# Output product in parts, with head norms, transposes and modulation placed tile by tile around it, in a two-layer hybrid transformer kernel

## The chip, the cores and the metric

The kernel runs on one core of a Trainium2 chip. The metric is the device time of one execution in microseconds. TensorE (PE in the profile), VectorE (DVE), ScalarE (ACT), GpSimd (POOL) and SyncE (SP, which issues the weight transfers) run at the same time and wait for each other through semaphores.

## The reference

A block stack of depth 2 runs over 256 context tokens and 256 latent tokens of width 1024. Per layer:

```
h = x * (1 + mod[1]) + mod[0]                      # per-column modulation
p = h @ w_in                                       # 2608 columns
mix = concat[ head_norm(mLSTM) * sigmoid(gate),    # 256 columns
              window attention,                    # 512 columns
              head_norm(GLA) * silu(gate) ] @ w_out    # 256 columns, then 1024x1024
x = layer_norm(ALPHA * x + mod[2] * mix)
h = x * (1 + mod[4]) + mod[3]
y = swiglu(h)      (layer 0: dense, 2816 hidden)   or  top-2 of 8 experts (layer 1, 3584 hidden)
x = layer_norm(ALPHA * x + mod[5] * y)
```

Layer 0 computes all 512 tokens (four tiles of 128). In layer 1 only the 256 latent tokens (two tiles) go through the output product and the experts.

## The kernel before

Each engine has its own hand-ordered program; what one engine does next is fixed, and counting semaphores (`sm(name)`) join them. Weights come in chunks of 512 columns into `GW`, two slots of 2 MB, by `by_rows` and `gate_up` on SyncE; `DW` takes the down weights. There are eight PSUM banks of 512 fp32 columns.

A layer goes: gate rows and modulated, transposed tokens (`h_context` on ACT for the context half, `h_latent` on DVE), the input product in three passes of high and low halves (L307, L310, L311), mLSTM, attention (L1871 to L1896), GLA (L1919 to L1955), the concat, the output product (L1989), residual and layer norm (L1116 to L1124 on DVE, L833 to L845 on ACT), then the feed-forward stage.

Around the output product the order is this. PE ends `g_values(1)` (L1948, L1955); DVE copies the GLA result of every tile out of PSUM (L1347), centres it per head (`centre`, L1245 to L1249), multiplies by weight and gate (L1355, L1356), waits for ACT's reciprocal roots (L833, L834: Ln, then Exp) and scales mLSTM and GLA columns (L1361). Only then PE transposes the concat (L1980), ACT and DVE copy it to `HT` (L970, L1365), and PE runs the product for all tiles, first column half, then second (L1989). DVE sums tile after tile; when the last is done, ACT forms all roots and normalises all tiles (`normalise`, L844, L845). In layer 0 PE then waits for all four tiles, makes the gate rows of the second norm (`gate_products(1)`, L1736; diagonals by DVE, L1073; copies to `GATE` by ACT, L686), and transposes and modulates (L1747, L691, L696, L1085, L1081). After that ACT and DVE split the first feed-forward weights (`write_hi` L272, `write_lo` L281, `write_down_hi` L981, `write_down_lo` L1396), and DVE clears the sum (L1390).

The dense feed-forward loop (`in_pairs`, 44 steps, one per chunk and tile) is: `up(k+1)` with `turn(k)` (L2024) put in before its last two blocks, then `second(k)` (L2075 to L2080). `turn(k)` waits for `hidden(k)` (DVE L1378), which waits for the silu (ACT L481). The first four steps also do the affine part of the layer norm on DVE (`affine`, L1096, L1097).

ScalarE loads a table set ahead of a function that the loaded set lacks; Ln and Exp alternate between two sets here (L876, L878, L947, L949, L833, L834).

## Time and profile before

| | |
|---|---|
| three runs, median (lowest, highest) | 2644.59 us (2643.35, 2648.85) |
| the profiled execution: its own time, its span | 2639.21 us, 2637.4 us |
| busy in the span | PE 2324.8 us (88%), DVE 1617.1 us (61%), ACT 1222.1 us (46%) |
| chain that ended last | PE 82%, DVE 8%, ACT 4%, DMA 3% |
| granted PE clock, mean | 0.888 |

The table gives totals; the stages differ. Layer 0's mixer ends at about 545 us, its output product runs from 567 to 622 us, the dense feed-forward loop to 1040 us, layer 1's output product from 1411 to 1440 us, and the experts from 1490 to 2611 us. In a timeline row the numbers are start and length in us; in brackets stands the idle time before and what ended it.

### The profile page before, as it was taken

The page shows a single profiled execution, that of the slowest core. Times are in us where ns is not written, and L with a number is a line of the kernel's source. Part 1 is how long each engine was busy: PE and PEld are TensorE (multiplying, and loading weights), DVE is VectorE, ACT ScalarE, POOL GpSimd, SP SyncE. Part 2 cuts the span into 40 slices and gives each one's busy share as a digit, 9 for nine tenths or more (in the row PEclk, how much of TensorE's full clock was granted, in tenths as well). Part 3 has the DMA queues.
Part 4 walks back from the last instruction along what each step waited for, and adds up shares of the span by engine and source line. Part 5 has one row for each costly group of instructions (what it writes and reads, how often), then busy time and mean ns, then how long its engine had stood idle before and what let it go on. Part 6 is the DMA issues. An engine that isn't in the chain of part 4 may idle for free.

```text
span 2637.4 us, 27760 instructions
## 1 busy us (share of the span) xinstructions
PE 2324.8 (88%) x10381; PEld 1800.3 (68%) x10382; DVE 1617.1 (61%) x1758; ACT 1222.1 (46%) x1239; POOL 5.4 (0%) x17
## 2 busy tenths in 40 slices
PE   4698889666999997797976899999999999999995
PEld 1397555532888885695643777888888888888784
DVE  0323355435544444524553698898989888988886
ACT  0311433213222221424321577777777777776673
POOL 0000000000000000000000000000000000000000
PEclk8799579578999999895657799999999999999998
DMA  8522037002222222130001499999999999999894
GB/s 308 206 82 91 0 128 248 8 0 96 66 82 92 95 95 70 42 101 31 1 1 68 143 359 342 367 358 368 355 366 356 369 356 366 357 361 345 316 368 145
DMA packets 241574, 521.41 MB, mean 198 GB/s; under 512 B 11268, under 2 KB 46808, under 8 KB 241368
## 3 DMA queue, kind: packets, MB, share of 16 engines
q1 hardware_dynamic: 237360, 512.14, 54.3%
q10 hardware_dynamic: 4136, 8.22, 0.9%
q8 instruction: 50, 0.82, 0.1%
q14 instruction: 28, 0.23, 0.0%
HBM read 519.27 MB, written 1.05 MB: 197 GB/s over the span
## 4 chain that ended last, share of the span: by engine, by line
PE 82%; DVE 8%; ACT 4%; DMA 3%; issue 1%; SPq 1%; ACTq 1%; DVEq 0%
PE bank L2121 9%; PE bank L2122 9%; PE bank L2123 9%; PE bank L307 6%; PE bank L310 6%; PE bank L311 6%; PE bank L2150 4%; PE bank L2151 4%; PE bank L2152 4%; PE bank L1989 3%; PE bank L1829 2%; DMA GW<-in_w_ada_dram 2%; PE bank L1695 2%; PE bank L2075 2%; PE bank L2079 2%; PE bank L2080 2%
## 5 line engine op out<-in xcount | busy, mean ns | idle before, releaser
L2122 PE MATMUL bank<-GW_hi_lo,SC_hi_lo 128*128 128x512 f32 x1008 | 398.6, 395 | 0.0
L1476 DVE TENSOR_TENSOR GW_hi_lo<-GW,HT_hi_lo 128x2048 fp32r<-128x2048 f32 x126 | 287.8, 2291 | 43.6 <-ACT HT_hi_lo L707 42.6
L311 PE MATMUL bank<-SC_hi_lo,HT_hi_lo 128*128 128x512 f32 (+4 forms) x736 | 274.8, 373 | 0.0
L707 ACT ACTIVATE HT_hi_lo<-GW 128x2048 fp32r<-128x2048 f32 x126 | 241.6, 1920 | 62.7 <-DMA GW<-in_moe_w_gu_dram 61.0
L2122 PEld LDWEIGHTS bank<-GW_hi_lo,SC_hi_lo 128*128 128x128 f32 x1008 | 190.4, 189 | 41.7
L2121 PE MATMUL bank<-HT_hi_lo,SC_hi_lo 128*128 128x512 f32 x504 | 201.3, 399 | 6.4 <-DVE SC_hi_lo L1502 5.5
L2123 PE MATMUL bank<-HT_hi_lo,SC_hi_lo 128*128 128x512 f32 x504 | 200.4, 398 | 0.0
L2151 PE MATMUL bank<-DW_hi_lo,SC_hi_lo 128*128 128x512 f32 x496 | 194.8, 393 | 0.0
L1482 DVE TENSOR_TENSOR DW_hi_lo<-DW,LNR_hi_lo 128x2048 fp32r<-128x2048 f32 x62 | 142.1, 2291 | 27.1 <-ACT LNR_hi_lo L717 25.9
L707 ACT ACTIVATE X_hi_lo<-GW 128x2048 fp32r<-128x2048 f32 x63 | 121.0, 1920 | 80.7 <-DMA GW<-in_moe_w_gu_dram 80.7
L1476 DVE TENSOR_TENSOR GW_hi_lo<-GW,SC_hi_lo 128x2048 fp32r<-128x2048 f32 x63 | 144.4, 2291 | 22.5 <-ACT SC_hi_lo L707 22.3
L1482 DVE TENSOR_TENSOR DW_hi_lo<-DW,SC_hi_lo 128x2048 fp32r<-128x2048 f32 x62 | 142.1, 2292 | 21.1 <-ACT SC_hi_lo L717 21.1
L1476 DVE TENSOR_TENSOR GW_hi_lo<-GW,X_hi_lo 128x2048 fp32r<-128x2048 f32 x63 | 144.2, 2290 | 16.0 <-ACT X_hi_lo L707 15.7
L311 PEld LDWEIGHTS bank<-SC_hi_lo,HT_hi_lo 128*128 128x128 f32 x736 | 140.7, 191 | 19.4
L307 PE MATMUL bank<-SC_hi_lo,BIG_hi_lo 128*128 128x512 f32 x352 | 144.1, 409 | 9.6 <-DVE GW_hi_lo L281 9.6
L707 ACT ACTIVATE SC_hi_lo<-GW 128x2048 fp32r<-128x2048 f32 x63 | 121.5, 1928 | 54.0 <-DMA GW<-in_moe_w_gu_dram 54.0
L307 PE MATMUL bank<-SC_hi_lo 128*128 128x436 f32 (+3 forms) x384 | 136.2, 355 | 11.6 <-DVE GW_hi_lo L281 11.6
L717 ACT ACTIVATE LNR_hi_lo<-DW 128x2048 fp32r<-128x2048 f32 x62 | 119.1, 1920 | 50.1 <-DMA DW<-in_moe_w_down_dram 50.0
L717 ACT ACTIVATE SC_hi_lo<-DW 128x2048 fp32r<-128x2048 f32 x62 | 119.3, 1925 | 45.4 <-DMA DW<-in_moe_w_down_dram 45.4
L310 PE MATMUL bank<-GW_hi_lo,BIG_hi_lo 128*128 128x512 f32 x352 | 139.5, 396 | 0.0
L310 PE MATMUL bank<-GW_hi_lo,SC_hi_lo 128*128 128x436 f32 (+3 forms) x384 | 135.9, 354 | 0.0
L1000 ACT ACTIVATE SC_hi_lo<-bank 128x256 fp32r<-128x256 f32 x44 | 16.9, 385 | 238.2 <-PE bank L2024 238.2
(336 smaller groups left out, 4577.5 us busy)
## 6 DMA issues: line engine op xcount, KB each, us to landing
GW<-in_moe_w_gu_dram SPq DMA_DIRECT2D x252, 1024.0 KB, 5.1
DW<-in_moe_w_down_dram SPq DMA_DIRECT2D x124, 1024.0 KB, 4.9
GW<-in_w_ada_dram SPq DMA_DIRECT2D x96, 512.0 KB, 5.9
GW<-in_ffn_w_gu_dram SPq DMA_DIRECT2D x44, 512.0 KB, 4.7
GW<-in_w_in_dram SPq DMA_DIRECT2D x40, 436.0 KB, 4.0
DW<-in_ffn_w_down_dram SPq DMA_DIRECT2D x11, 1024.0 KB, 4.8
GW<-in_w_out_dram SPq DMA_DIRECT2D x16, 512.0 KB, 4.7
GW<-in_w_in_dram SPq DMA_DIRECT2D x8, 428.0 KB, 4.0
```

Source lines behind the costliest of these rows:

```text
L307: ins = nc.tensor.matmul(dst, lh, rh, start=kt == 0, stop=False)
L310: nc.tensor.matmul(dst, lh, rl, start=False, stop=False)
L311: out.append(nc.tensor.matmul(dst, ll, rh, start=False, stop=kt == KT - 1))
L707: A(e_hi(w, 4 * h, 4 * WC), view(*e_raw(w, 4 * h, 4 * WC)), ACT.Copy).then_inc(sm(f"ehi_{w}"), 1)
L717: A(ed_hi(m, final), view(*ed_raw(m, final)), ACT.Copy).then_inc(sm("ehi_down"), 1)
L1476: V.tensor_tensor(rview(*at), view(*at), e_hi(w, 4 * h, 4 * WC).bitcast(F32), ALU.subtract).then_inc(sm(f"elo_{w}"), 1)
L1482: V.tensor_tensor(ed_lo(m, final), view(*ed_raw(m, final)), ed_hi(m, final).bitcast(F32), ALU.subtract).then_inc(sm("elo_down"), 1)
L2121: mm(dst, xh, e_hi(w, kt), start=kt == 0, stop=False)
L2122: mm(dst, xh, e_lo(w, kt), start=False, stop=False)
L2123: ins = mm(dst, xl, e_hi(w, kt), start=False, stop=kt == KT - 1)
L2150: mm(dst, hh, wh, start=c == 0 and q == 0, stop=False)
L2151: mm(dst, hh, wl, start=False, stop=False)
```

## The change

In layer order:

- The column halves of `w_out` go to `GW` (first) and `DW` (second) at once; the first feed-forward chunk goes to the other `GW` slot, its down weights to `DW` once the output product is done.
- mLSTM columns get their root and scale, and the GLA gate its weight, inside the attention steps.
- PE transposes six of the eight concat blocks around `g_values(1)`, and the product's parts of these six blocks run for two tiles before the GLA blocks are ready; the last two blocks follow.
- In layer 0 sums, normalisation, transposes and modulation go tile by tile: `sum_tile`, `normalise(i, n)`, `tile_transposes`, `h_first`; tile 3's transposes stand behind the first `up`.
- The gate rows of the second norm are made in steps 4 to 7 of the feed-forward loop; the first adds into the sum are copies, the clearing goes.
- ACT loads one set that has Exp and Ln by hand, and the Silu set ahead of the feed-forward stages; automatic loads go.
- The other layer norms are also normalised tile by tile.

The diff, cut to its core:

```diff
+        OUT_BANK = [[4, 6, 0, 2], [None, None, 4, 6]]
...
-    for i in range(N_OUT):
-        by_rows(base["out", l] + i, None, w_out[l], i * WC)
+    by_rows(base["out", l], None, w_out[l], 0)
+    if l:
+        sp.wait_ge(sm("f_down"), SF)
+    for q in range(4):
+        sp.dma_start(view(DW, 2 * q * WC, (WC, 2), (1, WC)),
+                     w_out[l].rearrange("(k p) n -> p k n", p=P)[:, 2 * q:2 * q + 2, WC:2 * WC]).then_inc(sm("wo_loaded"), 16)
     if l == 0:
         for j in range(2):
             gate_up(base["ff", 0] + j, None, ffn_w_gu[0], D_FF, 0, j * FC)
+            if j == 0:
+                sp.wait_ge(sm("o_mm"), 2 * NT)
...
+sp.wait_ge(sm("o_mm"), 2 * NT + 4)
...
+def normalise(i, n):
+    act.wait_ge(sm("r_var"), NORMED[i] + n + 1)
+    step(rstd(view(ST, 65 + 2 * n, (1, 1)), view(ST, 80 + n, (1, 1)), 1.0))
+    step(A(view(ST, 84 + n, (1, 1)), view(ST, 80 + n, (1, 1)), ACT.Identity, scale=view(ST, 84 + n, (1, 1))))
+    A(xt(n) if i < 2 else ysum(n), ysum(n), ACT.Identity, scale=view(ST, 80 + n, (1, 1)),
+      bias=view(ST, 84 + n, (1, 1))).then_inc(sm("r_norm"), 1)
+def h_first(t):
+    act.wait_ge(sm("x_T"), KT + 2 * t + 1)
+    for kt in range(4):
+        ins = A(view(HT, kt * 512 + t * P, (1, P)), bank[OUT_BANK[0][t]][:, kt * P:(kt + 1) * P], ACT.Identity,
+                scale=column(1, 1, kt, t // 2), bias=column(1, 0, kt, t // 2))
+        if kt % 2:
+            ins.then_inc(sm("h_ctx"), 1)
+    for half in range(2):
+        act.wait_ge(sm("h_lat" if half else "h_ctx"), KT + 2 * t + 2)
+        A(rview(BIG, NT * D + half * 2048 + t * P, (512, 4), (1, P)), view(HT, half * 2048 + t * P, (512, 4), (1, P)),
+          ACT.Copy).then_inc(sm("h_hi"), 1)
...
+    def norm_rstd(q):
+        act.wait_ge(sm("ssq"), 2 * sum(N_TO[:l]) + q + 1)
+        rstd(view(ST, SSQ + 4 * q, (1, 4)), view(ST, RST + 4 * q, (1, 4)), 1.0 / HD).then_inc(sm("rst"), 1)
...
+    for kt in (0, 2, 4):
+        concat(kt)
+    for n in range(nto):
+        norm_rstd(nto + n)
     if l == 0:
-        gate_rows(1)
-        h_context(1)
+        act.wait_ge(sm("g_pv"), 2)
+        for half in range(2):
+            write_hi(act, "ff", base["ff", 0], None, half)
+    concat(6)
+    normalise(2 * l, 0)
+    normalise(2 * l, 1)
+    if l == 0:
+        normalise(0, 2)
+        h_first(0)
+        h_first(1)
+        normalise(0, 3)
+        h_first(2)
+        h_first(3)
...
+        def gate_row(k):
+            act.wait_ge(sm("gate_mm"), k + 1)
+            A(view(GATE, (k - 4) * 512, (1, 512)), bank[2 + k % 2][:, :], ACT.Copy).then_inc(sm("gate_row"), 1)
...
+def sum_tile(i, n, t):
     l = i // 2
-    outs = OUTS[l]
+    g = (t // 2) * D if i < 3 else 0
     dve.wait_ge(sm("gate_row"), 4 * (min(i, 2) + 1))
+    if i % 2 == 0:
+        for cc in range(2):
+            dve.wait_ge(sm("o_mm"), sum(2 * m for m in N_TO[:l]) + 2 * n + cc + 1)
+            step(V.tensor_tensor(ysum(n, cc * 512, 512), bank[OUT_BANK[l][t] + cc][:, :],
+                                 view(GATE, g + cc * 512, (1, 512)), ALU.mult))
+    else:
+        step(V.tensor_tensor(ysum(n), ysum(n), view(GATE, g, (1, D)), ALU.mult))
+    step(V.scalar_tensor_tensor(ysum(n), xt(t), ALPHA, ysum(n), ALU.mult, ALU.add))
+    step.also(V.bn_stats(view(ST, 240, (1, 6)), ysum(n, 0, 512)))
+    step(V.bn_stats(view(ST, 246, (1, 6)), ysum(n, 512, 512)))
+    step(V.bn_aggr(view(ST, 64 + 2 * n, (1, 2)), view(ST, 240, (1, 12))))
+    V.tensor_scalar(view(ST, 84 + n, (1, 1)), view(ST, 64 + 2 * n, (1, 1)), -1.0, None, ALU.mult).then_inc(sm("r_var"), 1)
...
+    for kt in (1, 3, 5):
+        concat(kt)
...
+    def normed(n):
+        x = view(BIG, outs[n] * NIN + C_GQ, (64, 4), (1, 64))
+        dve.wait_ge(sm("rst"), 2 * sum(N_TO[:l]) + nto + n + 1)
+        V.tensor_tensor(x, x, view(ST, RST + 4 * (nto + n), (1, 4), (0, 64)), ALU.mult).then_inc(sm("cat"), 1)
...
+        centre(bank[t][:, 0:256].rearrange("p (h c) -> p h c", c=64), x, view(SC, NSQ, (64, 4), (1, 64)), nto + n)
+        step(V.tensor_tensor(big(t, C_GQ, 256), big(t, C_GQ, 256), big(t, C_GG, 256), ALU.mult))
+        if n:
+            normed(n - 1)
+    normed(nto - 1)
+    concat(7)
+    if last:
+        layer_norm(2)
+        h_latent(3, False)
+    else:
+        sum_tile(0, 0, 0)
+        sum_tile(0, 1, 1)
+        for half in range(2):
+            write_lo(dve, "ff", base["ff", 0], split_base["ff", 0], None, half)
+        sum_tile(0, 2, 2)
+        h_first(0)
+        h_first(1)
+        sum_tile(0, 3, 3)
+        h_first(2)
+        h_first(3)
...
+    def gate_diagonal(k):
+        s_, half = divmod(k - 4, 2)
+        dve.wait_ge(sm("gate_mm"), k)
+        for q in range(4):
+            ins = V.tensor_scalar(view(SC, FT + q * P, (1, P)), ident, mod(0, 5, half * 4 + q, s_), None, ALU.mult)
+        ins.then_inc(sm("diag"), 1)
...
+    def out_part(t, kts):
+        n = base["out", l]
+        for cc in range(2):
+            for kt in kts:
+                w = gw(n, kt) if cc == 0 else view(DW, kt * WC, (1, WC))
+                ins = mm(bank[OUT_BANK[l][t] + cc][:, :], view(HT, kt * 512 + t * P, (1, P)), w, start=kt == 0,
+                         stop=kt == KT - 1)
+                if t == NT - 1 and (cc == 0 and kt == 3 or cc == 1 and kt == kts[0] and kts[-1] == KT - 1):
+                    ins.then_inc(g_free[2 * g_slot(n) + cc], 1)
+                if kt == KT - 1:
+                    ins.then_inc(sm("o_mm"), 1)
...
+    def tile_transposes(t):
+        pe.wait_ge(sm("r_norm"), t + 1)
+        for kt in range(KT):
+            ins = T.transpose(bank[OUT_BANK[0][t] + kt // 4][:, (kt % 4) * P:(kt % 4 + 1) * P], xt(t, kt * P, P), ident)
+            if kt % 4 == 3:
+                ins.then_inc(sm("x_T"), 1)
...
+    pe.wait_ge(sm("cat_m"), sum(N_TO[:l + 1]))
+    pe.wait_ge(sm("g_acopy"), 2 * l + 2)
+    for kt in range(4):
+        concat(kt, 4 + kt)
+    g_values(1, concat_attended)
+    pe.wait_ge(sm("c_act"), 4 * l + 3)
+    pe.wait_ge(sm("c_dve"), 4 * l + 3)
+    ready(base["out", l])
+    pe.wait_ge(sm("wo_loaded"), 64 * (l + 1))
+    for t in outs[:2]:
+        out_part(t, range(6))
+    pe.wait_ge(sm("cat"), sum(N_TO[:l + 1]))
+    for kt in (6, 7):
+        concat(kt, kt - 4)
     pe.wait_ge(sm("c_act"), 4 * (l + 1))
     pe.wait_ge(sm("c_dve"), 4 * (l + 1))
-    for cc in range(N_OUT):
-        n = base["out", l] + cc
-        ready(n)
-        for t in outs:
-            for kt in range(KT):
-                ins = mm(bank[t * 2 + cc][:, :], view(HT, kt * 512 + t * P, (1, P)), gw(n, kt), start=kt == 0,
-                         stop=kt == KT - 1)
-            ins.then_inc(sm("o_mm"), 1)
-        for h in range(2):
-            pe.drain().then_inc(g_free[2 * g_slot(n) + h], 1)
+    for t in outs[:2]:
+        out_part(t, range(6, KT))
     if l == 0:
-        pe.wait_ge(sm("r_norm"), NORMED[0] + NT)
+        out_part(2, range(KT))
+        tile_transposes(0)
+        tile_transposes(1)
+        out_part(3, range(KT))
+        tile_transposes(2)
...
+                pe.wait_ge(sm("h_lo"), KT + 2 * (kk + 1))
             up(k, kk, "ff", n0 + ch, i0 + ch, moved,
                lambda kt: (tokens_hi(1, kt, t * P, P), rview(HT, kt * 512 + t * P, (1, P))),
                t == 0, t == NT - 1, False, (lambda: turn(k - 1, kk - 1)) if k else None)
+            if isinstance(kk, int) and kk == 0:
+                tile_transposes(3)
+            if isinstance(kk, int) and 4 <= kk < 8:
+                pe.wait_ge(sm("diag"), k + 1)
+                pe.wait_ge(sm("gate_row"), max(k - 1, 4))
+                mm(bank[2 + k % 2][:, :], cst("ones", n=P), view(SC, FT, (1, 512)), start=True,
+                   stop=True).then_inc(sm("gate_mm"), 1)
...
```

## Rows read from the trace of the kernel before

**Rows 1.** Stages: window, length, busy PE PEld DVE ACT POOL, PEclk, DMA, GB/s

```profile
528.00:545.00 17.00, 12.22 (x48) 8.31 (x46) 2.48 (x2) 3.35 (x5) 0.00 (x0) 0.50 0.00 0
566.00:622.00 56.00, 55.02 (x128) 24.15 (x128) 13.81 (x20) 1.27 (x1) 0.00 (x0) 1.00 0.16 57
700.00:1040.00 340.00, 338.20 (x1497) 272.05 (x1495) 144.47 (x187) 80.42 (x107) 0.00 (x0) 1.00 0.27 91
```

**Rows 2.** Timeline of PE, layer 0: start, length, instruction, output and input

```profile
533.02 1.97 PE L1948 MATMUL bank<-BIG,SC 128*128 128x64 f32 x8 [4.68 <-DVE SC L1343]
...
543.78 1.12 PE L1955 MATMUL bank<-SC 128*64 128x256 f32 x4
560.25 5.52 PE L1980 MATMUL bank<-CS,BIG 128*128 128x128 f32 x32 [15.35 <-DVE BIG L1361]
566.61 27.70 PE L1989 MATMUL bank<-GW,HT 128*128 128x512 f32 x64 [0.83 <-ACT HT L970]
594.68 27.70 PE L1989 MATMUL bank<-GW,HT 128*128 128x512 f32 x64 [0.38 <-issue]
634.24 6.10 PE L1736 MATMUL bank<-SC,CS 128*128 128x512 f32 x8 [11.85 <-ACT X L845]
...
671.35 0.40 PE L2075 MATMUL bank<-BIG_hi_lo,SC_hi_lo 128*128 128x512 f32 x1
```

**Rows 3.** Timeline of ACT and DVE, layer 0, between GLA and feed-forward stage

```profile
528.45 2.06 ACT L961 ACTIVATE SC<-bank 128x512 f32<-128x512 f32 x4 [26.27 <-PE bank L1955]
...
622.50 0.69 DVE L1116 TENSOR_TENSOR BIG<-bank,GATE 128x512 f32<-128x512 f32 x1 [2.28 <-PE bank L1989]
...
626.18 0.17 DVE L1124 TENSOR_SCALAR ST<-ST 128x4 f32<-128x4 f32 x1
...
626.71 1.28 ACT L834 ACT_TABLE_LOAD   x1
...
628.57 1.24 ACT L845 ACTIVATE X<-BIG,ST 128x1024 f32<-128x1024 f32 x1
```

**Rows 4.** The same engines, pieces that a feed-forward step takes

```profile
636.35 0.87 DVE L1073 TENSOR_SCALAR SC<-CS,MOD 128x128 f32<-128x128 f32 x4 [8.44 <-PE bank L1736]
...
653.42 1.90 ACT L981 ACTIVATE BIG_hi_lo<-DW 128x2048 fp32r<-128x2048 f32 x1
...
659.35 2.28 DVE L1396 TENSOR_TENSOR DW_hi_lo<-DW,BIG_hi_lo 128x2048 fp32r<-128x2048 f32 x1
...
671.97 0.42 DVE L1378 TENSOR_TENSOR SC<-SC,bank 128x256 f32<-128x256 f32 x1 [0.90 <-ACT SC L481]
```

**Rows 5.** Windows of one us, columns as in rows 1

```profile
563.00:564.00 1.00, 1.00 (x7) 1.00 (x6) 0.04 (x1) 0.60 (x1) 0.00 (x0) 0.50 0.00 0
564.00:565.00 1.00, 1.00 (x11) 1.00 (x10) 0.72 (x2) 0.50 (x1) 0.00 (x0) 1.00 0.00 0
1041.00:1042.00 1.00, 0.00 (x0) 0.00 (x0) 1.00 (x2) 0.00 (x0) 0.00 (x0) 0.93 0.00 0
```

**Rows 6.** Timeline, end of the feed-forward stage, and the chain's piece behind it

```profile
1039.31 0.39 PE L2080 MATMUL bank<-BIG_hi_lo,SC_hi_lo 128*128 128x512 f32 x1
...
1057.81 0.17 DVE L1124 TENSOR_SCALAR ST<-ST 128x4 f32<-128x4 f32 x1
...
1065.86 3.63 PE bank L1736 x4
```

**Rows 7.** Timeline, layer 1: end of GLA, output product, layer norm

```profile
1397.88 1.12 PE L1955 MATMUL bank<-SC 128*64 128x256 f32 x4
...
1425.87 13.97 PE L1989 MATMUL bank<-GW,HT 128*128 128x512 f32 x32 [0.38 <-issue]
...
1447.35 1.23 DVE L1096 TENSOR_TENSOR BIG<-BIG,LNR 128x1024 f32<-128x1024 f32 x1 [3.55 <-ACT BIG L845]
```

**Rows 8.** Timeline, last layer norm

```profile
2629.34 1.22 DVE L1096 TENSOR_TENSOR BIG<-BIG,LNR 128x1024 f32<-128x1024 f32 x1 [3.55 <-ACT BIG L845]
```

**Rows 9.** Timeline of ACT, layer 0, GLA decays

```profile
484.38 1.28 ACT L947 ACT_TABLE_LOAD   x1
```

144 lines of the change are left out of this document (67 added, 77 removed).

## The prediction

> **What bounds the kernel now.** The shares by engine come first and mislead: PE is busy for most of the span, but not everywhere for the same reason. So I read the windows by stage next. In the dense feed-forward loop PE is busy 338 of 340 us, and in the output product 55 of 56 us, at a granted clock of 1.00 [rows 1]; there only PE work removed or added counts. Then the timelines at the seams. In layer 0 PE's last GLA product begins at 543.78; the transposes begin at 560.25 after 15.35 us idle, the output product runs 566.61 to 622.4, and the first down product of the feed-forward loop begins at 671.35 [rows 2]. So 49 us lie between the product's end and 671.35, of which up(0) and up(1) need 2 x 5.55 (24 passes each at 0.231 us, the loop's pace: 338.20 us over 1497 instructions, few of them short [rows 1]). Layer 1 has the same seam with two tiles [rows 7], each layer norm ends in an ACT tail behind the last tile [rows 3, 6, 8], and DVE and ACT are mostly idle beside the product (13.8 and 1.3 of 56 us [rows 1]).
>
> All times below are against the profiled execution, 2639.2 us with a span of 2637.4; the median of the runs is 5.4 us above it, and I carry that over.
>
> **Layer 0 from GLA to the first down product.** I lay out the new order on the old time axis.
> - After g_values(0) PE now waits for ACT's four copies before it may transpose: 528.45 + 2.06 = 530.5 [rows 3]. Sixteen transposes at the half clock, 0.215 each (four in 0.86), end at 534.0; DVE's mask copy is ready at 533.0, when g_values(1) began before [rows 2]. So g_values(1) starts 1.0 late; eight more transposes (1.7) stand inside it. It ends at 547.6 instead of 544.9: +2.7.
> - Then, instead of waiting, PE runs 24 logical products (two tiles, two halves, six blocks). One costs 27.70 / 32 = 0.866 [rows 2], so 20.8. The clock is 0.50 through the whole GLA stage [rows 1] and rose 3.75 us after the dense transposes began [rows 2, 5]; I charge 2.2 for the same rise inside the product. End: 570.6. DVE's head norms (2.05 a tile, as L1245 to L1249 took, and two multiplications of 0.46) take about 12.5 with ACT's roots, to 560, and are covered.
> - Two blocks of transposes and copies, 1.8, then eight products, 6.9: tile 0 is whole at 575.9, tile 1 at 579.3.
> - Tile 2's sixteen products, 13.9, end at 593.2; transposes of tiles 0 and 1, 1.8; tile 3's products end at 608.9; transposes of tile 2, 0.9: 609.8. One sum_tile costs 4.6 (3.85 from the second half's multiplication at 622.50 to the end [rows 3], 0.72 for the first half), one normalise 2.2 (without a table load). Tiles 0 to 2 are modulated by 607 (an estimate: ACT 1.7 for four 128-column blocks, as a 256-column one, L691, took 0.55, plus two splits of 0.63, L696; DVE beside it). up(0) starts at 609.8 with nothing to wait for, at full clock.
> - Tile 3: sum to 613.5, normalised 615.7. up(0) ends at 615.4; transposes to 616.6. up(1) reaches turn(0) at 620.8. Here the cover ends. ACT has, in order, h_first(2) and h_first(3) to 621.7, write_down_hi 1.90, a Silu table load 1.28 and silu(0) 0.4; DVE has write_down_lo, 2.28, behind write_down_hi [rows 4], and only then hidden(0): 626.4. PE stands about 5.6 us. That is longer than the 2.2 us after which the clock fell behind the feed-forward loop [rows 5, 6], so I add 2 for a new rise. affine(0), 2.5, stands ahead of the split that the down product needs: second(0) starts at about 629.4, and with the rise effectively 631.6.
>
> 671.35 - 631.6 = **39.7 gained**. The removed clearing (3.5), the old weight splits and the gate rows (6.10 [rows 2]) lie in the old stretch before 671.35 and are not counted again. The down weights are loaded only from 608.9 on; the same loads took 4.8 us to landing (median in the page's table of DMA issues), so even at twice that they are there before ACT asks for them at 621.7.
>
> **Gate rows inside the loop.** Four times PE, after up(k), waits for gate_diagonal(k), which DVE does only behind hidden(k), which waits for silu(k). From up's end to hidden's end is 1.04 (the row at 671.97 plus 0.42, against 671.35), four diagonals 0.87 [rows 4], and 0.05 for the signal: a stall of 1.95. Queued behind it on PE are second(k-1) and up(k+1), the path itself. Then the product, 0.87. 4 x 2.85 = **11.4 lost**. From below 3.5 (stall fully hidden), from above 20 (each stall also drops the clock, 2 us each).
>
> **The layer norms.** Behind the feed-forward loop ACT's tail of four tiles spans 1057.81 to 1065.86 [rows 6]. Now only the last tile's, 2.2, stays, and DVE has three more small negations (0.2 each): 8.05 - 0.2 (the negation itself) - 2.2 - 0.6 = **5.05 gained**. In the last norm the affine part waits 3.55 for ACT [rows 8]; now tile 0 is normalised beside tile 1's sum, so 3.55 less 0.2: **3.3 gained**.
>
> **Layer 1's seam.** g_values(1) ended at 1399.0 [rows 7]. It starts as before (eight transposes fit into the mask copy) and has four transposes more: 1399.9. 24 products 20.8, clock rise 2.2, two blocks 1.1, eight products 6.9: 1430.9 against 1439.85, 8.95 earlier. Both tiles finish within 3.5, less than a sum_tile of 4.6, so the sums end at 1436.6 and affine starts there, against 1447.35 [rows 7]: **10.75 gained**. What is late next is DVE, no longer ACT. The expert loads start with the product's end as before, so they move along.
>
> **Table loads.** Automatic loads stand in ACT's order; most fall into idle time. On the path outside the norms is the one between Exp and Ln of the GLA decays, 1.28 at 484.38 [rows 9], once a layer: **2.6 gained**. Those of the norms are inside the terms above. By the Trainium skill (ScalarE: Activation LUTs, What ACT_TABLE_LOAD costs) a switch of sets costs 1.283 us and a drain of 1.38 us besides; by that, six loads on the path would give some 8 us more, 2587. The load here ends at 485.66 and Ln starts at once: the trace shows the load alone, and the drain nowhere.
>
> **Attention.** Six tiles' roots and two multiplications of 0.46 move into the attention steps, where DVE and ACT have a us or more free in each. From below 0, from above 8.7 (1.45 a tile, nothing hidden); I take **1 lost**, near the lower end, as no step that has them was DVE's longest. The expert stage: 0; the Silu load moves ahead of weight copies whose cover is about a us.
>
> **Sum.** -39.7 + 11.4 - 5.05 - 3.3 - 10.75 - 2.6 + 1 = -49.0. Profiled 2590.2; median 2644.6 - 49.0 = **2595.6 us**. Ends: layer 0's seam 33 to 45 (clock rises and turn(0)'s stall cost more, or nothing), layer 1's 7 to 14; with the bounds above, -22 to -67.
>
> **Rivals.**
> - *The gate rows are hidden* (DVE reaches the diagonal before PE is through): no stall, 2645 - 57 = 2588. For it: DVE is idle 57% of the loop. Against: the order silu, hidden, diagonal is strictly behind up(k). 8%.
> - *The clock falls at each new stall*: some 2 us at each of the four stalls and once or twice more in the seams, 2606. For it: the clock fell 2.2 us after PE stopped at 1039.7 [rows 5, 6], and the new stalls last 1.95. Against: PE is full before each. 17%.
> - *Slower: the output products run at 1.2 GHz throughout.* Before, dense transposes led into the product and the clock rose in them [rows 5]; now it follows the GLA products, which ran at 0.50 with PE busy 12.2 of 17 us [rows 1]. The whole would cost 55.4 + 27.7 - 4.4 = 79 more: 2674. It decides from 62% of that on. Against: the old product was dense and stayed at 1.00, and the new parts are as dense. 3%.
> - *The change doesn't do what it says*: the GLA norm isn't covered or tile 3 holds everything, gain under 5 us. DVE's 12.5 against PE's 20.8 speaks against it. 2%.
>
> **Numbers.** Forecast 70%, with its own range 2585 to 2606. The range that holds all but 2 in 10, widened to the lower rival and to the bounds, is 2577 to 2614. A measurement can tell about 0.2%, 5 us, from no change: faster 94%, same 2%, slower 4%.
>
> **What would show it.** Right: product rows beginning before 550 with parts of 24; no idle time of PE over 2 us before 609; a wait of 4 to 6 us before the first turn, released by DVE L1378's successor; four waits of about 2 us for the diagonal in the loop's steps 4 to 7; one affine right behind the sums in layer 1; no table load between Exp and Ln. Wrong: a PEclk of 0.5 in the middle of the product, PE waiting for the concat's last two blocks or for modulation of tiles 0 to 2, or an expert stage whose length from its first product differs by more than 3 us.

## The result, and the profile after

The changed kernel takes 2577.76 us (median of 4 runs, 2565.25 to 2581.72) against 2646.72 for the kernel before beside it. The ratio is 0.9727, 95% interval 0.9704 to 0.9749; two later comparisons gave 0.9718 [0.9701, 0.9736] and 0.9738 [0.9715, 0.9761]. On the 2644.6 us of the forecast that is 69 to 75 us gained, where 49 were forecast. The direction is right, the size is not, and the time that follows, about 2572, lies below the range.

What single profiled executions say about the whole needs care here. The stretch of layer 0 from the first mLSTM transposes to the first GLA ones took anything from 227.6 to 245.4 us in nineteen of the twenty profiles, whether of the old code or the new (means 238.9 of five and 237.8 of fourteen); the twentieth, a_auto, has table loads in this stretch and took 251.5. So I compare stretch by stretch. The table gives means of two profiles of the kernel before and three of the changed one; the forecast column is the prediction's terms put on the same stretches (each layer's table load, 1.3, lies in its GLA stage).

| Stretch | before | after | change | forecast |
|---|---|---|---|---|
| Layer 0, first GLA transposes to first down product | 197.2 | 142.1 | -55.1 | -41.0 |
| Feed-forward loop | 368.4 | 380.3 | +11.9 | +11.4 |
| Norm behind it | 26.16 | 20.11 | -6.05 | -5.05 |
| Input products of layer 1 | 122.1 | 122.1 | 0 | 0 |
| Layer 1, mLSTM to GLA (attention) | 151.9 | 150.1 | -1.85 | up to +1 |
| Layer 1, first GLA transposes to router | 112.6 | 96.3 | -16.3 | -12.05 |
| Router to first expert product | 37.4 | 37.9 | +0.5 | 0 |
| Experts, first to last product | 1116.9 | 1115.0 | -1.9 | 0 |
| Last product to the end | 30.7 | 26.9 | -3.8 | -3.3 |
| Sum | | | -72.6 | -49 |

The sum agrees with the ratios. Four fifths of the surplus are in the two seams, 14.1 and 4.25 us. First the stages of the changed kernel (columns as in [rows 1]):

```profile
523.90:535.10 11.20, 11.20 (x70) 9.45 (x70) 4.31 (x4) 1.79 (x3) 0.00 (x0) 0.79 0.00 0
535.15:594.70 59.55, 58.68 (x162) 27.70 (x161) 34.25 (x66) 17.49 (x35) 0.00 (x0) 1.00 0.00 1
640.00:980.00 340.00, 333.76 (x1466) 266.94 (x1467) 144.05 (x197) 80.26 (x107) 0.00 (x0) 1.00 0.25 83
```

The first row answers to the GLA row of [rows 1]: there the second value products ran at a granted clock of 0.50 with PE idle over a quarter of the time, here PE is busy throughout and the mean clock is 0.79. The second is the output product with everything woven into it, busy 58.7 of 59.6 us at 1.00. The third answers to the loop's row of [rows 1]: 4.4 us less busy per 340, with the four waits of 6.9 in it and four more products.

The timeline of PE over layer 0's seam, which answers to [rows 2]:

```profile
520.47 1.12 PE L2051 MATMUL bank<-SC 128*64 128x256 f32 x4
523.90 3.65 PE L2069 MATMUL bank<-CS,BIG 128*128 128x128 f32 x16 [2.32 <-ACT SC L989]
527.35 1.62 PE L2044 MATMUL bank<-BIG,SC 128*128 128x64 f32 x8
528.90 0.65 PE L2051 MATMUL bank<-SC 128*64 128x256 f32 x4
529.48 1.10 PE L2044 MATMUL bank<-BIG,SC 128*128 128x64 f32 x8
...
532.71 1.09 PE L2069 MATMUL bank<-CS,BIG 128*128 128x128 f32 x8
...
535.15 5.42 PE L2078 MATMUL bank<-GW,HT 128*128 128x512 f32 x12
...
557.77 1.96 PE L2078 MATMUL bank<-GW,HT 128*128 128x512 f32 x4 [0.87 <-DVE HT L1420]
...
609.91 0.44 PE L2149 MATMUL bank<-CS,SC 128*128 128x128 f32 x2 [4.28 <-DVE SC L1462]
...
612.85 0.77 PE L2208 MATMUL bank<-BIG_hi_lo,SC_hi_lo 128*128 128x512 f32 x1 [0.22 <-DVE SC_hi_lo L1496]
```

The early transposes start after ACT's copies, as forecast, and the first sixteen run at half clock (3.65 us, 0.23 each). Then the clock rises, at about 528.6, inside the first group of second value products, which takes 1.62. From there eight value products take 1.10 us instead of the 1.97 of [rows 2], four state products 0.65 instead of 1.12, the second eight transposes 1.09. The output product begins at 535.15, at full clock from its first row: six logical products (twelve rows) in 5.3 to 5.4 us. It never waits longer than 0.9. The one real wait behind it is the 4.28 before turn(0). The granted clock fell at about 610.6, just after that wait, and was back at 1.00 from 614.

In the feed-forward loop the four waits for the gate diagonal stand where the forecast put them (the waits of PE by what released them; total, times, longest):

```profile
PE bank L2185 <- DVE SC L1481: 6.9, 4, 1.7
```

The one of step 4, on the timeline, is followed by the product:

```profile
641.09 1.12 PE L2185 MATMUL bank<-SC,CS 128*128 128x512 f32 x2 [1.71 <-DVE SC L1481]
```

Layer 1's seam, to be read beside [rows 7]:

```profile
1334.35 1.97 PE L2044 MATMUL bank<-BIG,SC 128*128 128x64 f32 x8 [0.46 <-DVE SC L1416]
1336.25 1.12 PE L2051 MATMUL bank<-SC 128*64 128x256 f32 x4
...
1341.00 7.10 PE L2078 MATMUL bank<-GW,HT 128*128 128x512 f32 x12
1347.94 5.31 PE L2078 MATMUL bank<-DW,HT 128*128 128x512 f32 x12
...
1381.78 1.97 PE L2225 MATMUL bank<-CS,X 128*128 128x128 f32 x8 [10.07 <-DVE X L1148]
```

Here only eight transposes stand ahead of the second values; these run at half clock (1.97 and 1.12), and the first twelve rows of the product take 7.10 instead of 5.31 us. This seam went as the forecast had drawn layer 0's. What is different is the start of layer 1's GLA stage, its first sixteen transposes in the kernel before:

```profile
1339.81 3.68 PE L1919 MATMUL bank<-CS,BIG 128*128 128x128 f32 x16 [0.45 <-DVE BIG L1268]
```

and in the changed kernel, at a granted clock of 1.00 instead of 0.50:

```profile
1285.49 1.97 PE L2013 MATMUL bank<-CS,BIG 128*128 128x128 f32 x16 [0.45 <-DVE BIG L1335]
```

Behind the product DVE follows its own sums with the affine part at once, where it stood 3.55 us for ACT before [rows 7]:

```profile
1376.28 0.15 DVE L1173 TENSOR_SCALAR ST<-ST 128x1 f32<-128x1 f32 x1
1376.72 1.23 DVE L1147 TENSOR_TENSOR BIG<-BIG,LNR 128x1024 f32<-128x1024 f32 x1 [0.28 <-issue]
```

### The profile page after: what moved, and what is told of

The parts are those of the page before. It is cut to its first block, busy times and chain, and to the rows that moved or that the text cites. A ratio compares the mean times of both kernels' runs of the same rounds, so it can differ in the third digit from the quotient of the medians.

```text
span 2563.4 us, 27785 instructions
## 1 busy us (share of the span) xinstructions
PE 2305.0 (90%) x10381; PEld 1785.3 (70%) x10382; DVE 1612.1 (63%) x1773; ACT 1208.9 (47%) x1265; POOL 5.4 (0%) x17
## 4 chain that ended last, share of the span: by engine, by line
PE 83%; DVE 8%; DMA 3%; ACT 3%; issue 1%; ACTq 0%; SPq 0%; DVEq 0%
PE bank L2254 9%; PE bank L2256 9%; PE bank L2255 9%; PE bank L307 6%; PE bank L310 6%; PE bank L311 6%; PE bank L2283 4%; PE bank L2284 4%; PE bank L2285 4%; PE bank L2078 3%; PE bank L1923 2%; PE bank L1789 2%; DMA GW<-in_w_ada_dram 2%; PE bank L2208 2%; PE bank L2212 2%; PE bank L2213 2%
## 5 line engine op out<-in xcount | busy, mean ns | idle before, releaser
L1576 DVE TENSOR_TENSOR DW_hi_lo<-DW,SC_hi_lo 128x2048 fp32r<-128x2048 f32 x62 | 142.1, 2291 | 19.6 <-ACT SC_hi_lo L728 19.6
L311 PEld LDWEIGHTS bank<-SC_hi_lo,HT_hi_lo 128*128 128x128 f32 x736 | 140.3, 191 | 19.3
```

The lines of the kernel that those rows point to most:

```text
L311: out.append(nc.tensor.matmul(dst, ll, rh, start=False, stop=kt == KT - 1))
L1576: V.tensor_tensor(ed_lo(m, final), view(*ed_raw(m, final)), ed_hi(m, final).bitcast(F32), ALU.subtract).then_inc(sm("elo_down"), 1)
```

## Experiments

The theory after the result: the forecast had the order of the work right, and mis-sized the granted clock. It let the dense new transposes run at half clock and kept that clock through everything up to the product, where it charged a rise. In fact the rise fell at the start of the second value products. The rival: the clock rose for some other reason, and the surplus is chance or placement. Moments of the clock in some expectations below (114 us, 147 us) are on the trace's own clock records, some 11 us later than on the axis of the windows, where the same falls are at 103 and 136.

**The two kernels again.** `again_before` and `again_after` are the kernels as they stand.

> The kernel before, unchanged, profiled once more. It shows how much one profiled execution differs from the next at the same seams. Theory A (the change itself puts PE at full clock earlier): the stretches that the change does not touch, start to mLSTM and attention, vary by under 3 us between executions, so that the 6.4 us that the new kernel was faster between mLSTM's start and GLA's start would be an effect of the change. Theory B (where the clock rises is chance from one execution to the next): this execution differs from the first one in that stretch by several us, with no change of code.

> The changed kernel, unchanged, timed again over five rounds with a new profile. Both theories expect a ratio near 0.973 (about 71 us faster). Theory A: the granted clock is 1.00 again from the first concat transposes on, and the output product again begins some 13.6 us after layer 0's first GLA values (19.3 forecast), in both layers. Theory B: that distance is between 13.6 and 19.3 and differs between the layers and from the first profile, and the stretch from mLSTM to GLA takes 230 to 234 us instead of 227.6.

2655.78 us (a single run, span 2654.0) and 2571.12 us (2567.73 to 2581.78), ratio 0.9718. The profiled executions differ from the first ones by +16.6 and +16.6 us, and in both at least four fifths of it had arisen ahead of layer 0's GLA stage. The stretch from mLSTM to GLA in layer 0, in two executions of the changed kernel (windows; columns as in [rows 1]). The first profile:

```profile
243.90:471.49 227.59, 191.30 (x984) 124.92 (x984) 117.57 (x320) 89.37 (x219) 1.45 (x5) 0.75 0.37 128
```

and the second:

```profile
244.27:489.68 245.41, 208.91 (x984) 136.47 (x984) 117.69 (x320) 89.36 (x219) 1.45 (x5) 0.68 0.34 119
```

The same 984 matrix instructions, DVE and ACT busy as long as before, PE 17.6 us longer at a clock of 0.68 instead of 0.75. This stretch is a matter of the clock, and of the execution: here theory B holds. For layer 0's seam theory A holds in its main point: 13.4 us, after 13.6 in the first profile, from the first value products to the output product; but the clock was not full from the first transposes on, in either profile, and layer 1's seam kept its half clock.

**The early transposes behind the second values.** `a_late`:

```
-                for kt in range(4):
-                    concat(kt, 4 + kt)
-                g_values(1, concat_attended)
+                g_values(1)
+                ...
+                for kt in range(4):
+                    concat(kt, 4 + kt)
+                concat_attended()
```

> The six early concat blocks' transposes are all put behind the second GLA values instead of around them; everything else as in the changed kernel. Theory A (dense transposes ahead of the second GLA values raise the clock, so that these values and the product's start run at 2.4 GHz): the second GLA values go back to 11.9 us for four tiles, and the kernel is 5 to 9 us slower than the changed one. Theory B (chance): slower only by what the wait between the two GLA values hid, 2 to 3.5 us in layer 0 and 1 to 2 in layer 1, thus 3 to 5 us in all.

2586.05 us, ratio 0.9779 [0.9754, 0.9803]: some 15 us slower than the changed kernel, more than either theory had. The timeline of PE:

```profile
537.15 1.97 PE L2044 MATMUL bank<-BIG,SC 128*128 128x64 f32 x8 [4.68 <-DVE SC L1416]
539.05 1.12 PE L2051 MATMUL bank<-SC 128*64 128x256 f32 x4
...
548.96 5.08 PE L2069 MATMUL bank<-CS,BIG 128*128 128x128 f32 x24
554.87 1.52 PE L2078 MATMUL bank<-GW,HT 128*128 128x512 f32 x3 [0.83 <-ACT HT L994]
```

With nothing dense between the two value stages the second values are back at 1.97 and 1.12. From the first value products' end to the output product it takes 22.4 us, against 13.6 in the changed kernel; layer 1's seam is 3.1 longer. The output product and what follows, to up(0), take 59.54 against 59.57: the clock inside the product is not touched. Of the 15 us these two edited places are 8.9 and 3.1; the rest lies in unedited code. The 8.9 hold the lost cover of a wait as well as the clock, so this run alone does not price the clock.

**Dense transposes in the kernel before.** `b_dense` adds sixteen transposes whose result nobody reads to the old kernel:

```
                 g_values(0)
+                pe.wait_ge(sm("g_acopy"), 2 * l + 2)
+                for kt in range(4):
+                    for t in range(4):
+                        T.transpose(bank[4 + kt][:, t * P:(t + 1) * P], big(t0 + t % nto, C_GV, P), ident)
                 g_values(1)
```

> The kernel before, with sixteen 128x128 transposes of the GLA values into banks 4 to 7, whose result nobody reads, between the first and the second GLA value products, in both layers. A (dense transposes lift the granted clock, and it stays for the second value products): the second values start about 1 us later, but one group of eight products takes 1.1 instead of 1.97 us and one of four 0.65 instead of 1.12, so that they end 3 to 5 us earlier in layer 0 and 0 to 2 in layer 1; all behind moves with them, 3 to 7 us less than the kernel before, ratio 0.9975 to 0.999. B (the clock in the changed kernel rose for another reason: the products behind, the time since the stage began): the granted clock stays at 0.50 through the second values, which end 1 to 2 us later; ratio 1.000 to 1.002.

```profile
533.14 3.65 PE L1975 MATMUL bank<-CS,BIG 128*128 128x128 f32 x16 [2.23 <-ACT SC L961]
536.61 1.03 PE L1948 MATMUL bank<-BIG,SC 128*128 128x64 f32 x8
537.57 0.65 PE L1955 MATMUL bank<-SC 128*64 128x256 f32 x4
```

The timeline of PE shows theory A in layer 0: the same 3.65 us at half clock, and then value products at 1.03 to 1.11 and 0.65. The second values end 12.2 us after the first ones instead of 16.5; to the output product it is 34.8 instead of 38.3. In layer 1 sixteen transposes do the same:

```profile
1390.50 3.36 PE L1975 MATMUL bank<-CS,BIG 128*128 128x128 f32 x16 [2.23 <-ACT SC L961]
1393.69 1.00 PE L1948 MATMUL bank<-BIG,SC 128*128 128x64 f32 x8
```

But there not all of it stays: the product starts 1.7 us sooner and then runs 2.1 longer. The time, 2644.73 against 2644.66, ratio 1.0004 [0.9982, 1.0026], can't tell the 3 to 6 us that the stretch from GLA to the end lost (2158.9 against 2161.8 and 2164.7) from nothing. So it is shown that these transposes bring the clock's rise, and their worth in the old kernel only by stretches.

**More transposes in layer 1.** `a_dense1` puts eight more of them ahead of layer 1's second values, which makes sixteen as in layer 0.

```
+                if l:
+                    for kt in range(4):
+                        for t in range(2):
+                            T.transpose(bank[4 + kt][:, t * P:(t + 1) * P], big(2 + t, C_GV, P), ident)
                 for kt in range(4):
                     concat(kt, 4 + kt)
```

> The changed kernel with eight more transposes, read by nobody, ahead of the second GLA value products of layer 1, where only eight stand between the two (sixteen in layer 0). In the profiles of the changed kernel these values ran at half clock there and the first twelve rows of the output product took 7.1 us instead of 5.3. A (more dense transposes bring the clock up sooner): the second values run at full clock, the output product too, and from the first GLA step to the router 93 to 95.5 us instead of 96.3. B (the number does not matter, the moment does): 1.3 us longer by the added transposes, 96.3 to 98.

```profile
1341.13 1.94 PE L2105 MATMUL bank<-CS,BIG 128*128 128x128 f32 x8 [2.32 <-ACT SC L989]
1342.86 1.92 PE L2069 MATMUL bank<-CS,BIG 128*128 128x128 f32 x8
1344.57 1.81 PE L2044 MATMUL bank<-BIG,SC 128*128 128x64 f32 x8
1346.31 1.12 PE L2051 MATMUL bank<-SC 128*64 128x256 f32 x4
```

Theory A falls here. Sixteen transposes in a row, and the clock stays at half behind them; from GLA to the router 96.7 us against 96.3, and 2579.53 us as a whole. The clock rose only at about 1353.6, in the output product, 12 us after these transposes began. In b_dense sixteen transposes at the same place of layer 1, behind nearly the same wait (2.23 us, here 2.32), were followed by full clock. So the number of dense instructions alone does not settle when the clock rises; what else does is not shown. In layer 0 the clock had risen by the end of the first group of second values in each of the fourteen profiles of the changed kernel and its variants that have the sixteen transposes ahead of them, and in b_dense.

**The gate diagonal ahead of hidden.** `a_swap`, `a_swap2` and `a_swap3` are one kernel:

```
-                        hidden(k, kk)
                         if isinstance(kk, int) and 4 <= k < 8:
                             gate_diagonal(k)
+                        hidden(k, kk)
```

> In feed-forward steps 4 to 7 DVE makes the gate diagonal before the hidden product instead of behind it; all else as in the changed kernel. The forecast priced the stall that the old order makes at 1.95 us a step. Theory: the diagonal is then ready before PE asks, PE waits for nothing and the kernel is 7 to 8 us faster than the changed one (ratio to the kernel before about 0.970). Rival: PE then waits for the hidden product, which is made later by 0.9, and at most 1 to 3 us is gained in all, or the wait goes to another place of the same step.

> The changed kernel again, beside the runs below, as their basis. Theory: 2571 to 2578 us, a ratio near 0.972 to the kernel before; its stretch from the first mLSTM step to the first GLA step in layer 0 may lie anywhere from 227 to 246 us, since that stretch alone differed so much between executions of unchanged code, and from the first GLA step to the end it takes 2090 to 2092. Rival: the two medians seen so far (2577.8 and 2571.1) are luck of few runs, and this one lies outside them by more than 5.

> As a_swap: in steps 4 to 7 of the feed-forward loop the four multiplications that write the gate diagonal stand ahead of hidden(k) on DVE. A, from the profile of a_swap (loop 374.63 against 380.29): 6 us less than the changed kernel run beside it, and the 20 us that the times of a_swap showed were luck in the attention stretch of layer 0. B: 15 to 20 us less again, so that something outside the loop follows from the swap, which the profile of a_swap does not show.

> a_swap once more, for its profile alone. A: layer 1's stretch from mLSTM to GLA takes either about 132 us (execution near 2545) or about 150 (near 2565), nothing between, as the two profiles of this code so far. B: a value between, so that it varies continuously.

`a_swap` had 2551.26 us, ratio 0.9631 [0.9603, 0.9658]; `a_swap2` 2552.86, ratio 0.9669 [0.9645, 0.9692], beside 2572.45 for `after2`. The waits of PE in the loop of a_swap2:

```profile
PE bank L2185 <- DVE SC L1481: 1.3, 4, 0.3
```

against 6.9 in the changed kernel; the loop is 374.6 us instead of 380.3. That is 5.7 us, where 7 to 8 were expected. The kernel is 20 faster, twice, as theory B of a_swap2 had it. For the other 14 the profiles show a place in code that was not edited, layer 1's attention. Its stretch from 90 us after its start, of the changed kernel (windows):

```profile
1225.41:1249.41 24.00, 22.65 (x101) 15.66 (x102) 16.71 (x45) 9.07 (x26) 0.00 (x0) 0.78 0.00 1
1249.41:1285.49 36.08, 35.63 (x127) 25.77 (x125) 16.50 (x48) 11.72 (x33) 0.00 (x0) 0.53 0.00 1
```

and of a_swap2:

```profile
1224.43:1248.43 24.00, 22.35 (x126) 14.97 (x124) 18.94 (x54) 12.47 (x36) 0.00 (x0) 1.00 0.00 1
1248.43:1266.35 17.92, 15.82 (x99) 11.66 (x99) 13.84 (x38) 8.24 (x23) 0.00 (x0) 1.00 0.01 1
```

In the changed kernel the clock falls in the first of these windows and stays down for all of the second; in a_swap2 it stays full to the end, and the stage is over 18 us sooner (131.92 against 150.08). The profiled execution of a_swap, the slowest of its four at 2566.47, had 150.4; that of a_swap3, 2554.81, had 131.9 with 240.5 in layer 0. So the same kernel gives two lengths in different executions, and nothing was seen between 137 and 150.

**Shifting the start of layer 1's attention.** If the length hangs on the moment at which the stage starts, work added in front of it must be able to shorten it. `a_pad1` (n = 10), `a_pad2` (n = 20):

```
+                if l:
+                    for q in range(n):
+                        T.transpose(bank[6][:, (q % 4) * P:(q % 4 + 1) * P], big(q % 4, C_GV, P), ident)
                 for g in range(6):
                     for t in (outs if g in (2, 3) else range(NT)):
```

> The changed kernel with ten more 128x128 transposes (1.15 us at full clock), read by nobody, on PE ahead of the first mLSTM transposes of layer 1. In all profiles of the changed kernel the granted clock fell 114 us after that point and the stretch to the first GLA step took 150.1 us; in a_swap2 it stayed full to 147 us and the stretch took 131.9, although the code of the stretch is the same. A (whether the clock holds there depends on the moment at which the stretch starts): started 1.15 us later it holds as in a_swap2, and the kernel is some 17 us faster, 2552 to 2560, for 1.15 us of added work. B (the stretch follows from something else, or by chance from execution to execution): 150 us as before, the kernel 1 us slower.

> As a_pad1 with twenty transposes, 2.3 us. A: the start falls as in the profile of a_swap, where the clock fell at 115 us and the stretch took 150.4; the kernel is 1 to 3 us slower than the changed one, not 15 faster. B: the same as a_pad1, 1 us apart.

`a_pad1`: 2564.55 us (2559.25 to 2568.96), ratio 0.9685 [0.9662, 0.9707], with a stretch of 131.84. `a_pad2`: 2597.76 us (2591.29 to 2602.11), ratio 0.9809 [0.9786, 0.9832], with 163.35. The same windows, of a_pad1:

```profile
1244.83:1268.83 24.00, 22.36 (x126) 14.97 (x124) 18.87 (x54) 12.48 (x36) 0.00 (x0) 1.00 0.00 1
1268.83:1286.67 17.84, 15.74 (x98) 11.58 (x99) 13.84 (x38) 8.23 (x23) 0.00 (x0) 1.00 0.00 1
```

and of a_pad2:

```profile
1242.58:1266.58 24.00, 24.00 (x73) 15.95 (x72) 11.47 (x30) 7.63 (x22) 0.00 (x0) 0.50 0.00 1
1266.58:1315.93 49.35, 48.90 (x163) 35.69 (x163) 22.42 (x65) 14.63 (x41) 0.00 (x0) 0.50 0.00 0
```

Ten unread transposes, 1.15 us, make the kernel 7 to 13 us faster than the three medians of the changed kernel, less than the 17 expected though the stretch itself gives 18 (layer 0's took 243.8 in this profile). Twenty make it 20 to 26 slower: a third length, 163, that neither theory had. Theory A holds in its core, that work added ahead of the stage changes its length, and fails in its claim that 2.3 us more would bring back 150. There is one profile of each. The added transposes shift the start and also keep PE busy; a shift by waiting alone was not run. That the swap, which adds no work, gives 132 too speaks for the start's moment.

**The same in the kernel before.** `b_pad` has fourteen such transposes in the old kernel, `b_pad2` eleven.

> The kernel before, with fourteen 128x128 transposes (1.6 us at full clock), read by nobody, ahead of the first mLSTM transposes of layer 1. Its stretch from there to the first GLA step took 151.9 us in both profiles, with the granted clock falling at 114.6 us. A (the mode of this stretch hangs on its starting moment in any version of the kernel): the stretch takes about 132 us and the kernel 2627 to 2633, some 16 us faster, ratio 0.993 to 0.996. B (what a_pad1 and a_pad2 showed belongs to the changed kernel): 152 us, 1 to 2 us slower than before.

> b_pad with eleven transposes (1.27 us) instead of fourteen. A (the fast mode wants a start a little earlier than b_pad's, near that of a_pad1, a_swap2 and a_swap3): most or all runs at 2614 to 2632 and a stretch of about 132 us in the profile. B (b_pad's three fast runs were luck of another kind): most runs at 2646 to 2661 again.

`b_pad` fell apart into two groups, three of ten runs at 2614 to 2627 us and seven at 2648 to 2661; its profile, of the second group, shows a stretch of 162.0. Its ratio, 0.9953 [0.9914, 0.9992], rests on six of the ten, three of either group, and says little. `b_pad2` is steady: 2627.66 us (2617.79 to 2633.24), ratio 0.993 [0.9903, 0.9957], 17 us faster by eleven transposes that nobody reads. Its windows:

```profile
1288.14:1312.14 24.00, 22.23 (x125) 14.89 (x123) 18.15 (x52) 12.05 (x34) 0.00 (x0) 1.00 0.00 1
1312.14:1329.69 17.55, 15.75 (x100) 11.69 (x99) 12.99 (x36) 7.82 (x21) 0.00 (x0) 1.00 0.01 1
```

The stretch takes 131.55 instead of 151.9. So the lengths belong to the stage, not to the change; both kernels of this comparison stand in the middle one (151.9 and 150.1), and the 72 us are no gift of it, but for the 1.85 between the two and the 3 at the start of the GLA stage behind it (below).

**The first hidden rows.** In `a_order` ACT computes silu(0) and DVE hidden(0) ahead of the first down weights' high and low part, with the swap besides; `a_order2` also moves affine(0, 0) behind hidden(1).

```
                         silu_gate(act, A, k, kk)
+                        if isinstance(kk, int) and k == 0:
+                            write_down_hi(0, None)
...
                         hidden(k, kk)
+                        if isinstance(kk, int) and k == 0:
+                            write_down_lo(0, None)
```

> The swap of a_swap2, and at the start of the feed-forward loop ACT loads the Silu table and computes silu(0) ahead of the first down weights' high part, and DVE computes hidden(0) ahead of their low part. A (the wait of 4.28 us before turn(0) is the chain high part, table load, silu, low part, hidden): hidden(0) ends at about 607.5 instead of 609.85 on the time axis of the changed kernel, turn(0) starts 2.4 us earlier, and the first down product, which then waits for the low part, 1.5 us earlier; with the swap 7 to 9 us less than the changed kernel. B (the wait is set by h_first of the last two tiles): turn(0) stays where it is, and the first down product is up to 2 us later.

> As a_order, with affine(0, 0) moved behind hidden(1) on DVE. In a_order turn(0) came 2.3 us earlier as meant (PE idle 1.99 before it), but the first down product then waited 4.78 us for the low part of the hidden rows, which stood on DVE behind the weights' low part and the affine part of tile 0 (2.3 and 2.5 us). A: without the affine part in that queue the first down product comes 2.5 us earlier than in a_order and about 1 us earlier than in the changed kernel; from the first GLA step of layer 0 to that product 140 to 141 us against 141.4 to 142.5 there. B: it waits for the high part of the weights on ACT instead and stays within 0.5 us of a_order's. The whole time depends besides on the granted clock in layer 1's attention: 7 us below the changed kernel where it falls as there, 25 where it holds as in a_swap2.

The waits of PE on the timeline of a_order:

```profile
617.59 0.44 PE L2149 MATMUL bank<-CS,SC 128*128 128x128 f32 x2 [1.99 <-DVE SC L1462]
624.20 0.74 PE L2208 MATMUL bank<-BIG_hi_lo,SC_hi_lo 128*128 128x512 f32 x1 [4.78 <-DVE SC_hi_lo L1496]
```

and of a_order2:

```profile
624.41 0.44 PE L2152 MATMUL bank<-CS,SC 128*128 128x128 f32 x2 [1.99 <-DVE SC L1462]
628.51 0.47 PE L2211 MATMUL bank<-BIG_hi_lo,SC_hi_lo 128*128 128x512 f32 x1 [2.26 <-DVE SC_hi_lo L1496]
```

The wait before turn(0) falls from 4.28 to 1.99, as expected of the chain of silu and hidden. But in a_order the wait only moved: the low part of the hidden rows stood behind the weights' low part and the affine part, and the first down product came 1.4 us later than in the changed kernel (19.49 against 18.13 from up(0)). Without the affine part ahead of it, it comes 1.15 earlier (16.98). As a whole a_order has 2577.61 us, ratio 0.9759 [0.9736, 0.9783], 5 us slower than the changed kernel beside it where 7 to 9 less were expected, and a_order2 2566.32, 0.9683 [0.9657, 0.9708]; in both profiles layer 1's attention was back at 150, and with it the 14 us that the swap alone had won.

**Both together.** `a_best` is a_order2 with twelve transposes ahead of layer 1's attention.

> a_order2 with twelve more transposes (1.4 us) ahead of layer 1's first mLSTM transposes. A (the shift and the order add up): layer 1's stretch goes from 149.9 to about 132 us and the kernel to 2546 to 2553, ratio 0.963 to 0.966. B (the order moved the start already to where a further shift gives nothing): 2566 to 2570.

2553.08 us (2543.72 to 2563.99), ratio 0.9649 [0.9616, 0.9681], a stretch of 133.5: A. It is faster than both kernels of the comparison, and no faster than the swap alone (2551.26 and 2552.86).

**The tables and the norms alone.** `a_auto` takes out the hand-placed loads (the five calls of functions()); `a_batch` lets the norms 1 and 3 wait for all sums:

```
-                act.wait_ge(sm("r_var"), NORMED[i] + n + 1)
+                act.wait_ge(sm("r_var"), NORMED[i] + (N_TO[i // 2] if i % 2 else n + 1))
```

> The changed kernel without its hand-placed table loads, so that the automatic ones stand ahead of each logarithm, exponential and Silu again (the profile of before has 23 of 1.28 us, the changed kernel 5). A (tile by tile the norms need the roots more often, 24 times, and each now brings two loads): some 50 loads, 2.6 us in each of six to ten attention steps and 2.6 behind each of the last sums of a norm; 12 to 30 us slower than the changed kernel. B (the loads fall into idle time of ACT, as most did before, and only the one between Exp and Ln of each layer's decays counts): 2 to 5 us slower.

> The changed kernel where the two norms behind the feed-forward loop and behind the experts wait for the sums of all their tiles before ACT normalises the first, as before the change. A (the forecast's terms, without the table loads): the stretch between the loop's end and layer 1's gate products goes from 20.1 to about 26.5 us (four tiles of 2.1 instead of one), the end of the kernel from 27 to 29 us: 7 to 9 us slower. B: the sums on DVE are slowed by ACT's work beside them, which now goes, and it is 5 us or less. Besides, layer 1's attention keeps its mode (150 us), or its start is moved out of it.

`a_auto`: 2577.73 us, ratio 0.9738 [0.9707, 0.9769], with 59 loads. The time is below A's range and would speak for B, but layer 1's attention took 136.95 us in its profile, 13 less than in the changed kernel. Layer 0's attention took 251.5, more than in any other profile and 14 above their mean, as A's loads in the attention steps would have it; one profile can't tell the loads' share from that stretch's own spread. The stretches outside both show the loads: layer 0's seam 145.1 (142.1), the norm behind the loop 23.1 (20.1), GLA to router 98.1 (96.3), the end 28.4 (26.9), some 9 us in these four. Timeline of ACT at the last tile of that norm:

```profile
1037.84 1.28 ACT L843 ACT_TABLE_LOAD   x1
1039.14 0.29 ACT L843 ACTIVATE ST<-ST 128x1 f32<-128x1 f32 x1
1039.45 1.28 ACT L844 ACT_TABLE_LOAD   x1
1040.74 0.20 ACT L844 ACTIVATE ST<-ST 128x1 f32<-128x1 f32 x1
```

Each load is followed by its function 0.01 to 0.02 us after it. The Trainium skill (ScalarE: Activation LUTs, What ACT_TABLE_LOAD costs) puts a drain of 1.38 us beside each load. By that, an estimate, the two loads would cost 5.3 us here. The norm became 3.0 longer, so the trace shows the loads and not the drain. How the whole would have come out at 150 us of attention stays open.

`a_batch`: 2576.41 us, ratio 0.9732 [0.9702, 0.9763]. PE's row behind the loop:

```profile
1025.53 4.93 PE L1830 MATMUL bank<-BIG,CS 128*128 128x512 f32 x6 [26.18 <-ACT X L853]
```

The wait is 26.18 us, against 20.12 in the changed kernel and about 26.2 before it; the end of the kernel grows from 26.9 to 29.6. That is 8.7 us, within A's 7 to 9; the times, 4 us apart from the three medians' middle, can't resolve it, with layer 0's attention at 234.9 in this profile.

## Why the prediction was wrong, point by point

- **Layer 0's seam, the term that failed.** Forecast 39.7 and the table load's 1.3, measured 55.1. The step is the clock: the forecast held it at half through the second value products and the transposes in them, and let it rise only inside the product. From the end of g_values(0) to the product the forecast had 19.3 us, measured 13.6; all 5.7 follow from rows that ran at full clock (three groups of 0.87, four of 0.47, the transposes 0.8, a part of the first group 0.35). The 2.2 charged for a rise inside the product did not occur either: from its start to up(0) 59.57 instead of 62.2. a_late and b_dense show that the sixteen dense transposes bring this about in layer 0. The prediction had the row for it: it quoted that the clock rose 3.75 us into dense transposes [rows 5], and applied this to the product instead of to the place where its own new order makes PE dense first (there it rose some 4.7 us after the first of them).
- **turn(0).** Mechanism right, size a little off: 4.28 instead of 5.6 us of waiting, with silu, low part and hidden as the chain that a_order took apart. From up(0) to the down product, with the forecast's charge for the clock, 21.8 were meant and 18.1 measured. The clock did fall behind the wait, as charged with 2.2 us; up to the down product it cost 0.9 (13.6 us without the waits, against 12.7 in a_order2, where the clock held).
- **Basis.** 1.5 of the surplus is the one profile that the forecast rests on: its seam took 195.7, the repeat's 198.7.
- **Gate rows: the sum right.** Four waits of 1.71 to 1.72 instead of 1.95, and 5.0 us for the four products instead of 3.5, together 11.9 against 11.4. The clock did not fall at them, so that rival is out. a_swap shows that the waits were avoidable by order alone, 5.7 of the 11.9.
- **Norm behind the loop.** 6.05 against 5.05, shown by a_batch (6.1). The tail is as forecast (2.2); the three more negations did not lengthen DVE's sums, which took 17.9 us with them and 18.3 without. The last norm, 3.8 against 3.3.
- **Layer 1's seam.** 16.3 against 12.05. The product at half clock at its start is as forecast (30.7 us against 31.0). Most of the surplus arose ahead of it: PE's first 4 us of the GLA stage ran at full clock, which had risen in the last steps of attention, and gave 3 us there and 1.85 in attention. The other 1.2 are small differences in the product and in DVE's sums. This was a clock the prediction held constant because its own trace had it so. Why it rose is not shown, and it is not the change's own: a_pad2 and a_best, changed kernels with a shifted start, lack it (98.6 and 98.2 us to the router instead of 96.3), and b_pad and b_pad2, old kernels with one, have it. These 5 us are luck of where the stage lies.
- **Attention: not resolved.** The forecast's 1 us is below what that stage varies by.
- **Experts.** 1.9 us shorter with unchanged code, between -3.3 and +0.3 in single profiles; not explained.

Clock, over both layers, is thus 13 of the 23.6 us: 5.7 and 2.2 in layer 0's seam, 3 and 1.85 in layer 1. Of the steps named as visible signs, one was seen only in part: PE stood idle for 2.32 us ahead of the first transposes, which the forecast's own working had at 2.2, and for no more than 0.9 from there to turn(0). The others were seen, the early product rows, the first turn's wait, the four waits, the affine part behind its sums, and ACT's exponential and logarithm of the decays with no load between. Only the signs did not include the clock ahead of the product, which is where the size was decided. The rival of a product at 1.2 GHz throughout is out in layer 0; in layer 1 it was true for the product's first 3.4 us.

## What to carry to other kernels

Where a change moves dense work forward, ask for the granted clock of every stretch behind it, from the first dense instruction on, not only of the stretch that was moved. Compare by stretches between landmarks that both kernels have; a comparison of whole spans would have blamed or praised this change for 17 us that unchanged code took or left. And before an edit is credited with more than its own stretch shows (20 us for the swap, 5.7 in its loop), look for a stage whose clock has come to lie otherwise, and test that by shifting its start by a microsecond.

## What the hardware showed that was not expected

- Layer 1's attention, about 130 us of work, has lengths of 131.6 to 133.5, 150 to 152 and 162 to 163 us (137 once, with automatic table loads). The granted clock from 90 us on was 1.00 throughout in a_swap2, fell from 1.00 to 0.50 in the changed kernel, and was 0.50 in a_pad2. Work added ahead of the stage moves it from one length to another: 0, 1.15 and 2.3 us in one and the same kernel gave 150, 132 and 163. It does not fix it in every execution: one unchanged code gave 150.4 and 131.9 (a_swap, a_swap2), and b_pad's ten runs fell into two groups.
- Adding eleven useless transposes made the kernel before 17 us faster (ratio 0.993 [0.9903, 0.9957]). The Trainium skill (TensorE: Matmul & The Clock Gate, What's actually happening) says that where the clock's transition comes depends on when the first matmul lands, and puts the penalty of the ramp under 1% of a typical kernel span. The runs agree on the first in kind; beside the second, one stage here alone moves by 31 us, 1.2% of the span.
- Layer 0's attention varied from 227.6 to 245.4 us between executions at clocks of 0.75 and 0.68; this is as wide as the spread of the changed kernel's times (2565 to 2582).
- Sixteen transposes in a row led to full clock in layer 0 in all fifteen profiles that have them between the value products. In layer 1 they did in the kernel before (b_dense, value products at 1.00 us) and did not in the changed one (a_dense1, 1.81). Why was not settled.
